# Weight and bias of the first layer norm applied later, on GpSimd, to the residual rows

**Profile.** One profiled execution on the slowest core, in us unless ns is written; L12 is line 12 of the kernel. 1 busy time (PEld: TensorE's weight loads), 2 busy tenths in 40 slices (PEclk: granted clock), 3 DMA queues, 4 the chain that ended last, 5 costly groups with the idle time before them and its releaser, 6 DMA issues. The chain is left out here.

```text
span 1481.3 us, 23707 instructions
## 1 busy us (share of the span) xinstructions
PE 1370.8 (93%) x8939; PEld 1187.4 (80%) x8939; DVE 610.0 (41%) x1598; ACT 516.0 (35%) x964; POOL 365.1 (25%) x460
## 2 busy tenths in 40 slices
PE   4999999999999999988899987989987999999985
PEld 3999999999898989975666656978866788888842
DVE  6133212221323224115677656873554333333326
ACT  4522222132132222116546655540002334334336
POOL 5311140010202000001434213721133322322317
PEclk9999999999999999988999998999995999999998
DMA  7154385154534223956004008662116887888955
GB/s 214 46 168 159 114 227 158 48 153 102 178 84 144 62 65 84 141 190 136 1 2 160 20 24 264 215 235 86 71 50 198 264 269 256 270 278 275 323 231 196
DMA packets 188963, 228.31 MB, mean 154 GB/s; under 512 B 47606, under 2 KB 157302, under 8 KB 187486
## 3 DMA queue, kind: packets, MB, share of 16 engines
q1 hardware_dynamic: 176270, 186.25, 41.6%
q0 software_dynamic: 12592, 40.71, 8.7%
HBM read 167.89 MB, written 60.19 MB: 154 GB/s over the span
## 5 line engine op out<-in xcount | busy, mean ns | idle before, releaser
L1261 PE MATMUL psum<-proj_x_hi,proj_w_hi 128*128 128x362 f32 (+1 forms) x1056 | 358.6, 340 | 2.5 <-POOL proj_x_lo L1467 2.5
L1261 PE MATMUL psum<-proj_x_lo,proj_w_hi 128*128 128x362 f32 (+1 forms) x1056 | 347.9, 329 | 0.0
L1261 PE MATMUL psum<-proj_x_hi,proj_w_lo 128*128 128x362 f32 (+1 forms) x1056 | 347.8, 329 | 0.0
L1261 PEld LDWEIGHTS psum<-proj_x_hi,proj_w_hi 128*128 128x128 f32 x1056 | 200.5, 190 | 9.7 <-POOL proj_x_lo L1467 4.0
L1261 PEld LDWEIGHTS psum<-proj_x_lo,proj_w_hi 128*128 128x128 f32 x1056 | 200.8, 190 | 0.0
L1261 PEld LDWEIGHTS psum<-proj_x_hi,proj_w_lo 128*128 128x128 f32 x1056 | 200.3, 190 | 0.0
L1386 DVE TENSOR_TENSOR proj_w_lo<-proj_w_raw,proj_w_hi 128x1024 fp32r<-128x1024 f32 x44 | 53.9, 1225 | 271.1 <-ACT proj_w_hi L1294 271.0
L1323 ACT ACTIVATE proj_sig<-psum,proj_bias 128x362 f32<-128x362 f32 (+1 forms) x72 | 40.3, 563 | 241.3 <-PE psum L1261 232.4
L2852 PEld LDWEIGHTS psum<-moe_xgt,expert_gate_w 128*128 128x128 f32 x512 | 85.5, 194 | 13.2 <-issue 13.2
L2852 PE MATMUL psum<-moe_xgt,expert_gate_w 128*128 128x192 f32 x512 | 92.4, 335 | 0.7 <-ACT moe_xgt L2898 0.7
L2852 PE MATMUL psum<-moe_xgt,expert_up_w 128*128 128x192 f32 x512 | 88.4, 326 | 0.0
(11 more groups left out here) (492 smaller groups left out, 2412.3 us busy)
## 6 DMA issues: line engine op xcount, KB each, us to landing
proj_w_raw<-in_w_in SPq DMA_DIRECT2D x43, 512.0 KB, 5.0
expert_gate_w<-in_moe_w_gate SPq DMA_DIRECT2D x16, 1024.0 KB, 5.6
expert_up_w<-in_moe_w_up SPq DMA_DIRECT2D x16, 1024.0 KB, 10.9
expert_down_w<-in_moe_w_down SPq DMA_DIRECT2D x16, 1024.0 KB, 7.6
merge_sig<-gate_scratch SPq DMA_DIRECT2D x24, 544.0 KB, 3.8
gate_scratch<-proj_sig SPq DMA_DIRECT2D x48, 181.0 KB, 1.9
feature_scratch<-proj_feat SPq DMA_DIRECT2D x13, 512.0 KB, 3.0
token_scratch<-proj_tok SPq DMA_DIRECT2D x10, 512.0 KB, 4.7
```

The source lines that it names most:

```text
L1261: mm = nc.tensor.matmul(k.ps[u % RING][:, 0:w], b[wt][:, x % 2, kk, :], b[xx][:, kk, a0:a0 + w], start=(kk == 0 and i == 0), stop=(kk == K ...
```

**Starting point.**

| what | value |
|---|---|
| median of 3 runs | 1494.42 us (1486.82 to 1496.4) |
| profiled execution | 1482.88 us, span 1481.3 us |
| TensorE matmul busy | 1370.8 us, 93% |
| VectorE busy | 610.0 us, 41% |
| ScalarE busy | 516.0 us, 35% |
| GpSimd busy | 365.1 us, 25% |
| moved by DMA | 228.31 MB, 154 GB/s |

**Task.**

```python
xp = _layer_norm(x_prompt, ln_in_w, ln_in_b)
xs = _layer_norm(x_sample, ln_in_w, ln_in_b)
...
mix_p, st_p = _mixers_prompt(xp, *mix_w, slopes)      # projection, three token mixers, merge, @ w_out
xp = _layer_norm(alpha * xp + mix_p, ln1_w[l], ln1_b[l])
xp = _layer_norm(alpha * xp + _moe(xp, *moe_w), ln2_w[l], ln2_b[l])
```

**Patch.**

`project` stores the rows as the norm forms them, without weight and bias, straight from `x_in`, as soon as each tile is ready; the weight and bias rows, the `x_norm` buffers and the two passes are gone there. GpSimd's early loads now wait for those stores and for the last readers of `x_in` and `x_full`. In `mix_and_route` SyncE loads the weight and bias rows at the start, and GpSimd multiplies and adds on each residual tile before VectorE uses it. The residual has three buffers in place of two, and the third is loaded in the routing block. A placeholder `left_free` keeps the room of the removed buffers.

```diff
-XRES = 2
+XRES = 3
@@ project, SyncE
             load_w(2)
-            sp.dma_start(b["ln_w"][:, :], io["ln_in_w"].partition_broadcast(P)).then_inc(s["ln_rows_loaded"], 16)
-            sp.dma_start(b["ln_b"][:, :], io["ln_in_b"].partition_broadcast(P)).then_inc(s["ln_rows_loaded"], 16)
             sp.dma_start(k.const[:, FIRST:SPLITS[0]], ...)
+            for t in range(NT):
+                sp.wait_ge(s["xhat_done"], t + 1)
+                sp.dma_start(k.xn_dram[t * P:t * P + rows(t), :], b["x_in"][0:rows(t), t, :]).then_inc(s["xhat_stored"], 16)
...
-                    t = x - 3
-                    if 0 <= t < NT:
-                        sp.wait_ge(s["xnorm_done"], t + 1)
-                        sp.dma_start(k.xn_dram[t * P:t * P + rows(t), :], b["x_norm"][0:rows(t), t % NX, :])...
@@ project, VectorE
-                if 8 <= u < 8 + 3 * NT and u % 3 == 2:
-                    scale((u - 8) // 3)
@@ project, GpSimd
-            for t in range(NT):
...
-                nc.gpsimd.tensor_tensor(xn, xn, b["ln_b"][0:r, :], ALU.add).then_inc(s["xnorm_done"], 1)
-            for i in range(NX):
-                pool.wait_ge(s[f"xnorm_stored{i}"], 16 * len(range(i, NT, NX)))
+            pool.wait_ge(s["xhat_stored"], 16 * NT)
+            pool.wait_ge(s["xt_psum"], 3 * KD)
+            pool.wait_ge(s["x_lo_done"], 3 * KD)
             early_loads(pool)
@@ mix_and_route, SyncE, at the start
+            sp.dma_start(b["ln_in"][:, 0, :], io["ln_in_w"].partition_broadcast(P)).then_inc(s["ln_in_loaded"], 16)
+            sp.dma_start(b["ln_in"][:, 1, :], io["ln_in_b"].partition_broadcast(P)).then_inc(s["ln_in_loaded"], 16)
+            load_residual(k, sp, x_of(XRES - 1), ps, XRES - 1)
             for kk in range(WRAW, KD):
@@ mix_and_route, VectorE
-                dve.wait_ge(ps[f"xr_loaded{t % XRES}"], 16 * (t // XRES + 1))
+                dve.wait_ge(s["res_normed"], t + 1)
@@ mix_and_route, GpSimd
+            def residual(t):
+                r = rows(t)
+                pool.wait_ge(ps[f"xr_loaded{t % XRES}"], 16 * (t // XRES + 1))
+                nc.gpsimd.tensor_tensor(x_of(t), x_of(t), b["ln_in"][0:r, 0, :], ALU.mult).then_inc(s["res_scaled"], 1)
+                pool.wait_ge(s["res_scaled"], t + 1)
+                nc.gpsimd.tensor_tensor(x_of(t), x_of(t), b["ln_in"][0:r, 1, :], ALU.add).then_inc(s["res_normed"], 1)
+
+            pool.wait_ge(s["ln_in_loaded"], 32)
+            residual(0)
+            residual(1)
             for t in range(NT):
                 root(t)
+                if t + 2 < NT:
+                    residual(t + 2)
```

More of the change, by code:

```diff
@@ L1063, in project @@
     nc, io = k.nc, k.io
-    NX, RAW, XF, SIG, RING = 2, 3, 3, 3, 4
+    RAW, XF, SIG, RING = 3, 3, 3, 4
     st, b, s = phase(k, "proj", dict(
@@ L1067, in project @@
         x_hi=[P, KD, T], x_lo=[P, KD, T], w_raw=[P, RAW, KD, P], w_hi=[P, 2, KD, P], w_lo=[P, 2, KD, P], bias=[P, NB], sig=[P, SIG, 364]),
-        ["const_loaded", "tables_loaded", "ln_cols_loaded", "ln_rows_loaded", "stats_done", "mv_done", "ve_done", "rstd_done", "xhat_done", "xt_psum", "x_full_done", "x_hi_done", "x_lo_done",
-         "xscaled", "xnorm_done", "bias_loaded", "bias_scaled", "w_hi_done", "w_lo_done", "mm_done", "evac_done", "turned", "turn_copied", "new_copied", "dec_out"]
-        + [f"x_loaded{i}" for i in range(NT)] + [f"xnorm_stored{i}" for i in range(NX)] + [f"w_loaded{i}" for i in range(RAW)]
+        ["const_loaded", "tables_loaded", "ln_cols_loaded", "stats_done", "mv_done", "ve_done", "rstd_done", "xhat_done", "xt_psum", "x_full_done", "x_hi_done", "x_lo_done",
+         "xhat_stored", "bias_loaded", "bias_scaled", "w_hi_done", "w_lo_done", "mm_done", "evac_done", "turned", "turn_copied", "new_copied", "dec_out"]
+        + [f"x_loaded{i}" for i in range(NT)] + [f"w_loaded{i}" for i in range(RAW)]
         + [f"feat_stored{i}" for i in range(2)] + [f"tok_stored{i}" for i in range(2)] + [f"sig_stored{i}" for i in range(SIG)])
@@ L1073, in project @@
         b |= {n: first.enter_context(nc.sbuf_tensor(f"proj_{n}", shape, F32, side="right")) for n, shape in dict(
-            x_in=[P, NT, D], ln_w=[P, D], ln_b=[P, D], x_norm=[P, NX, D], x_full=[P, XF, 3 * P], feat=[P, 2, T], tok=[P, 2, PT, P]).items()}
+            x_in=[P, NT, D], left_free=[P, 4 * D], x_full=[P, XF, 3 * P], feat=[P, 2, T], tok=[P, 2, PT, P]).items()}
     ss = {n: nc.alloc_semaphore(f"side_{n}") for n in SIDE_SEMS}
@@ L1144, in scratch_free @@
         eng.wait_ge(s["new_copied"], len(FEAT))
-        for i in range(NX):
-            eng.wait_ge(s[f"xnorm_stored{i}"], 16 * len(range(i, NT, NX)))
+        eng.wait_ge(s["xhat_stored"], 16 * NT)
         for i in range(2):
@@ L1208, in _ @@
                             sp.dma_start(dst, v).then_inc(s[f"tok_stored{i % 2}"], 16)
-                    t = x - 3
-                    if 0 <= t < NT:
-                        sp.wait_ge(s["xnorm_done"], t + 1)
-                        sp.dma_start(k.xn_dram[t * P:t * P + rows(t), :], b["x_norm"][0:rows(t), t % NX, :]).then_inc(s[f"xnorm_stored{t % NX}"], 16)
                 if u == SIDE_FROM - 1:
@@ L1375, in statistics @@
                 nc.vector.tensor_scalar(b["var_eps"][0:r, t:t + 1], b["mean_var"][0:r, t, 1:2], EPS, None, ALU.add).then_inc(s["ve_done"], 1)
[L1377 to L1382, removed]
             def low(x):
@@ L1475, in _ @@
             nc.gpsimd.memset(zd[:, :, Z_MV:Z_MV + H * VW1].rearrange("p t (h d) -> p t h d", h=H)[:, :, :, HD:VW1], 1.0)
-            pool.wait_ge(s["ln_rows_loaded"], 32)
-            for t in range(NT):
-                r = rows(t)
-                xn = b["x_norm"][0:r, t % NX, :]
-                pool.wait_ge(s["xscaled"], t + 1)
-                nc.gpsimd.tensor_tensor(xn, xn, b["ln_b"][0:r, :], ALU.add).then_inc(s["xnorm_done"], 1)
-            for i in range(NX):
-                pool.wait_ge(s[f"xnorm_stored{i}"], 16 * len(range(i, NT, NX)))
+            pool.wait_ge(s["xhat_stored"], 16 * NT)
+            pool.wait_ge(s["xt_psum"], 3 * KD)
+            pool.wait_ge(s["x_lo_done"], 3 * KD)
             early_loads(pool)
@@ L2066, in early_tail @@
     pre = {n: stack.enter_context(nc.sbuf_tensor(f"pre_{n}", shape, F32)) for n, shape in dict(
-        w_raw=[P, WRAW, D], x_res=[P, XRES, D], lw=[P, D], lb=[P, D], w_r=[P, KD, NL], bias_r=[P, NL]).items()}
+        w_raw=[P, WRAW, D], x_res=[P, XRES - 1, D], lw=[P, D], lb=[P, D], w_r=[P, KD, NL], bias_r=[P, NL]).items()}
     pre |= {n: stack.enter_context(nc.sbuf_tensor(f"pre_{n}", [P, D], F32R)) for n in ("w0_hi", "w0_lo")}
@@ L2076, in load_wo, with load_residual @@
     eng.dma_start(pre["w_raw"][:, kk % WRAW, :], k.io["w_out"][0, kk * P:(kk + 1) * P, :]).then_inc(ps[f"wo_loaded{kk % WRAW}"], 16)
-def load_residual(k, eng, pre, ps, t):
-    eng.dma_start(pre["x_res"][0:rows(t), t % XRES, :], k.xn_dram[t * P:t * P + rows(t), :]).then_inc(ps[f"xr_loaded{t % XRES}"], 16)
+def load_residual(k, eng, dst, ps, t):
+    eng.dma_start(dst, k.xn_dram[t * P:t * P + rows(t), :]).then_inc(ps[f"xr_loaded{t % XRES}"], 16)
 def merge_branches(k, y, pre, ps):
@@ L2117, in _ @@
                     load_wo(k, sp, pre, ps, g - UNITS + WRAW)
-            for t in range(XRES):
-                load_residual(k, sp, pre, ps, t)
+            for t in range(XRES - 1):
+                load_residual(k, sp, pre["x_res"][:, t, :], ps, t)
             sp.dma_start(pre["lw"][:, :], io["ln1_w"][0].partition_broadcast(P)).then_inc(ps["ln1_par"], 16)
@@ L2273, in mix_and_route @@
     nc, io = k.nc, k.io
-    st, b, s = phase(k, "mix", dict(w_hi=[P, KD, D], w_lo=[P, KD, D], xt=[P, 2, KD, P], stats1=[P, 12], mv1=[P, NT, 2], ve1=[P, NT], rstd1=[P, NT],
+    st, b, s = phase(k, "mix", dict(ln_in=[P, 2, D], x_third=[P, D], w_hi=[P, KD, D], w_lo=[P, KD, D], xt=[P, 2, KD, P], stats1=[P, 12], mv1=[P, NT, 2], ve1=[P, NT], rstd1=[P, NT],
                               logit=[P, NT, NL], top=[P, NT, 4], hot_g=[P, NT, GROUPS], hot1=[P, NT, PER], hot2=[P, NT, PER], rank=[P, NT, GROUPS], best=[P, NT],
@@ L2277, in mix_and_route @@
                               hit1=[P, NT, NE], hit2=[P, NT, NE], hits=[P, NT, NE], before=[P, NT + 1, NE], place=[P, NT, NE], slot_f=[P, 2, NT], most_f=[P, 1], ranks=[P, CAP], own=[P, NT]),
-                     ["w_hi_done", "w_lo_done", "mix_mm", "res_added", "st1", "mv1_done", "ve1_done", "rs1", "x1_mul", "x1_row_done", "x1_turned", "x1_copied",
+                     ["ln_in_loaded", "res_scaled", "res_normed", "w_hi_done", "w_lo_done", "mix_mm", "res_added", "st1", "mv1_done", "ve1_done", "rs1", "x1_mul", "x1_row_done", "x1_turned", "x1_copied",
                       "logit_mm", "logit_read", "hits_done", "place_mm", "slots_done", "entry_set", "ranks_mm", "ranks_read", "own_hot", "first_mm", "first_ready", "r_chain", "r_args", "r_exp"]
                      + [f"x1_stored{i}" for i in range(XRES)])
-    x_of = lambda t: pre["x_res"][0:rows(t), t % XRES, :]
```

(3 more changed lines are left out.)

**Predicted.** The prediction took TensorE as the limit in the projection and the delayed output weights as the path at the routing block's start. It summed 0 + 0 + 3 us on 1494.4 to about 1497 us, range 1485 to 1509 us.

**After the run.** Change in run time: +0.7%.

The changed kernel takes 1500.38 us (median of 11 runs, 1491.18 to 1505.02), the kernel before in the same comparison 1486.88 us (11 runs, 1483.01 to 1496.4). The ratio is 1.007, with a 95% interval of 1.004 to 1.0099: 10.4 us slower (0.007 x 1486.9), between 5.9 and 14.7; the two medians lie 13.5 us apart, inside that interval. The profiled execution of the changed kernel took 1505.02 us, with a span of 1503.3 us.

A forecast was written before the change was run, and what follows sets the result against it.

The forecast's parts named there:

- no gain in the projection: Projection, 40 to 155 us: TensorE is the limit, so taking out the scale and bias passes gives back about 0 us.
- none lost in the steady tiles: Routing block: GpSimd's two added passes, 4.8 us for every 13.5 us tile, should cost the steady tiles 0 us.
- 3 us lost at the start of the routing block: Routing block's start: 1.5 MB queued ahead of the last four output weights take 4.1 us, 3 us of it counted.
- The slack that was read off: Steady tiles: VectorE finishes a tile's row at 1069.8 us, TensorE turns it at 1073.6 us, 3.8 us of slack.
- its 4.1 us: Block's start: time for two broadcast rows and a third residual tile, 1.5 MB, at 362 GB/s on the SyncE queue.
- the residual of a tile is prepared two tiles ahead and is ready long before its product ends: Routing block: claimed of a tile's residual, in support of 0 us cost for the steady tiles.
- the way to a clearly slower kernel: Routing tiles: GpSimd slows VectorE's chain from 6.0 to 12 us, costing 18 us, total 1515; slower by over 1%: 0.09.

**Why the prediction was right, and where it was not.**

The forecast was 1497 us, 0.2% slower, with no gain in the projection, none lost in the steady tiles, and 3 us lost at the start of the routing block. The kernel took 1500.4 us, within its range of 1485 to 1509, and 0.7% (10.4 us) slower. That the time came within 3.4 us of the forecast is in part luck: the forecast was counted from the first three runs of the kernel before, 1494.4 us, while its eleven runs have a median of 1486.9 us. A base 7.5 us too high made up for a step 7.4 us too small.

**The main cause.** The kernel is slower because the work taken out of the projection, where it was free, comes back at the start of the routing block, where the first tile waits for it. The two broadcast rows (weight and bias), queued ahead, make the last four output weights late, and GpSimd's passes on the residual of tiles 0 and 1 run beside VectorE's low parts of these weights and slow them from 1.2 to 2.5 us each; TensorE waits 8.0 us for low parts, where it waited for none. (A weight's low part is what is left of it after rounding; VectorE makes it ahead of the product.) The block, from the first low part to the first matmul that follows the ninth tile, grew from 131.3 to 141.1 us, by 9.8 us. With rows and passes both left out it was 131.6 us and the kernel as fast as before (ratio 0.9998, 95% interval 0.9968 to 1.0027). With the passes of only the first two tiles left out and the output weights issued first it was 132.5 us, and the ratio 1.002 (0.9996 to 1.0045). The 9.8 us lie inside the interval of the whole loss, 5.9 to 14.7 us; whether a later stage adds to it stays open (last section).

**Right: the projection gives nothing back.** TensorE is busy 114.85 of 115 us in the stretch from 40 to 155 us, 115 before, while VectorE fell from 31.9 to 22.8 us. Keeping all of the projection's change and dropping the rows and passes gave the old time, not a better one.

**Right: the steady tiles hardly pay.** From the first to the ninth residual sum it is 108.9 us, against 108.0. The slack that was read off, 3.8 us between a finished row and its turn, took the blow: VectorE's last pass over a row runs beside GpSimd and takes 3.35 us in place of 1.28.

**Mis-sized: the term of 3 us for the block's start.** It counted one thing, 1.5 MB queued ahead of the output weights, and took 3 of its 4.1 us without a working. It measured 9.8 us, from two causes that each cost 5.8 us alone. The loads ahead: with the rows loaded and no passes made, the block was 137.1 us, 5.8 more than before. In the changed kernel the weights landed 9.3 us after issue instead of 4.8, so 4.5 us late, close to the 4.1. With the rows loaded and no passes TensorE stood still for 4.5 us, and the granted clock was 0.50 from 992 to 998 us, the lower of its two levels, 1.2 GHz; a product took 0.63 us there and 0.40 later. The kernel before also had 0.50 at its block's start (983 to 986 us), so the share of the clock is not separated. The third residual tile, one third of the 1.5 MB, cost next to nothing: with it alone ahead of the weights the block was 131.6 us. The passes: the forecast put what they do at the block's start at nothing, without a reason. With the passes alone, on rows already on chip, the block was 137.1 us too; on top of the loads they bring 4.0 us (141.1 - 137.1). The four late low parts take 9.89 us beside GpSimd and 5.00 without it.

**Wrong: "the residual of a tile is prepared two tiles ahead and is ready long before its product ends".** That holds from tile 2 on. Tiles 0 and 1 have no earlier tile beside which they could be prepared; their four passes (4.7 us a tile even undisturbed) can't start before the rows land, 7.6 us after the first of them was issued. So another order of the queue did not remove the loss. With the weights issued first, the low parts ran as before, but the first sum of product and residual waited 5.25 us for GpSimd, and the block was 140.4 us.

**The right rival in the wrong place.** The slowing of VectorE by GpSimd was named as the way to a clearly slower kernel, 2.2 us in each of 8 tiles. It exists, but in a steady tile only the row's last pass meets a pass of GpSimd, one of five, and the slack takes it. At the block's start, where seven low parts feed TensorE one by one, there is no slack. A low part, which reads two operands in SBUF, went from 1.22 to 3.4 us at most, and the row's last pass, which also reads two, from 1.28 to 3.35. What the row's other passes do beside GpSimd is seen where the weights were issued first: during GpSimd's passes from 1000.96 to 1005.85 us, the residual sum, whose second operand is in PSUM, kept 1.22 us and the statistics, with one operand, 0.7 us, but the row's other pass with two operands in SBUF took 2.82 us instead of 1.28. The Trainium skill's page "SBUF — State Buffer", section "Who interferes with whom", states that a VectorE instruction with two SBUF inputs contends with a GpSimd instruction that reads SBUF, and that one with at most one SBUF input does not, outside VectorE's 2-port modes. The traces agree on these passes: the row's pass of 1083.95 us in the changed kernel ends 1.1 us after GpSimd's pass (1083.82 to 1086.22), where an undisturbed one takes 1.28 us, and GpSimd's next one, started at 1086.29, takes 3.26 us instead of 2.40. They take turns. But one SBUF input alone is no safe sign: with the passes held back until the low parts were done, a small cast with a single SBUF input took 2.23 us beside GpSimd's pass instead of 0.18. No trace shows in which mode it ran.

**What to carry to other kernels.**

Work that an engine does for free beside a saturated one is not free at the start of a later block: here the first tile had no tile before it to hide behind, and every load and pass stood on its path, 9.8 us in all. When a pipeline is said to run two tiles ahead, cost tiles 0 and 1 by themselves: when do their inputs land, and what else is due then? And before giving elementwise work to GpSimd, look for VectorE instructions with two SBUF operands at the same time, and ask whether those have slack.

**What the runs showed that had not been expected.**

The experts' stage came out in two ways. TensorE waited 2.2 to 3.2 us for expert 1's gathered rows in four profiles: the kernel before, and the changed one with rows and passes both left out, with the passes held back until the low parts were done, and with the weights first and the passes from tile 2 on. It waited 9.2 to 12.0 us in the other four: the changed kernel, and this with the rows loaded but no passes, with the passes on rows already on chip, and with the weights first. There the stage from first to last gate matmul was 279.5 to 283.1 us instead of 273.5 to 275.8. In the kernel before and in the changed one (SyncE's and GpSimd's issues, TensorE's first gate products):

```profile
1137.79 5.17 PE L2852 MATMUL psum<-moe_xgt,expert_gate_w 128*128 128x192 f32 x16 [0.65 <-ACT moe_xgt L2898]
...
1146.76 0.98 POOL L2799 DMA_INDIRECT moe_xg<-x_scratch,moe_idx_from  x1 [0.83 <-POOL moe_idx_from L2790]
...
1150.95 0.39 SPq L2250 DMA_DIRECT2D expert_gate_w<-in_moe_w_gate  x1
```

```profile
1151.64 2.86 PE L2849 MATMUL psum<-moe_xgt,expert_gate_w 128*128 128x192 f32 x16 [0.65 <-ACT moe_xgt L2895]
...
1162.16 0.98 POOL L2796 DMA_INDIRECT moe_xg<-x_scratch,moe_idx_from  x1 [0.83 <-POOL moe_idx_from L2787]
...
1162.49 0.39 SPq L2231 DMA_DIRECT2D expert_gate_w<-in_moe_w_gate  x1
```

In the changed kernel TensorE began expert 0 at a granted clock of 1.00 (1151.6 to 1154.5 us; 16 products in 2.86 us), in the kernel before at 0.55 (1137.8 to 1143.0 us; 5.17 us). So it was done with expert 0's first weights sooner, and the next 2 MB were issued 0.3 us after the gather instead of 4.2 us. In the four profiles with the long wait they were issued between 0.7 us before and 0.7 us after the gather, in the four with the short one 3.4 to 4.2 us after it. That the weights hold up the gather is what this order suggests; no run took the order apart. The kernel before ranged from 1478.7 to 1496.4 us over all comparisons, so medians a few us apart say little here, and the parts of the cause were read from the block. But the block is not the whole account: with the passes on rows already on chip the kernel lost at least 8.0 us (lower end of its interval), 5.8 of them in the block. Whether the change makes the long wait more frequent stays open: there is one profile of each kernel.
